# Hybrid decoder step: running sums as 128-row tiles, norm gains applied in the merge, attention first in the merge and loaded during the scan

## What was changed

Five things are changed. The tiles that hold the running sums get 128 rows, the added rows filled with zeros (segm) and ones (segw), in place of 18. The division in the scan becomes one multiply by the inverse norm, in place of four operations that also apply the per-channel gain; the gain is applied in the merge, as a scale of ScalarE's rounding and of VectorE's subtraction. The merge takes the attention first, then the two halves of the mixer. The token buffer hT and the ring of weight slabs live on past the scan: three chunks of attention output and the first two weight slabs of the merge are loaded from the scan's SyncE queue. The scan no longer waits at its end for the stores of the final state, which ScalarE awaits in the merge instead.

```diff
-  v.tensor_copy(S.segw, K.ones[0:2 * GH + 2] ...)
+  v.tensor_copy(S.segw, K.ones ... [P, GROUPS * TT, P])
+  v.tensor_scalar(S.segm, K.ones ... [P, SEG_BUFS * GH, P], 0.0, None, ALU.mult)
...
 scan, SyncE:
+                if n in (8, 16):
+                    W.load(sp, n // 8 - 1)
+                if n in (12, 20, 24):
+                    chunk = slice(CW * ((12, 20, 24).index(n)), CW * ((12, 20, 24).index(n)) + CW)
+                    sp.dma_start(hT[:, :, chunk], A["s_att"].rearrange("k p n -> p k n")[:, :, chunk]).then_inc(K.att_in, 16)
...
-            sp.wait_ge(fin_out, 16 * GROUPS)
...
 scan, VectorE, divide(n):
-                for j in range(4):
-                    k = 136 + 4 * g + j
-                    v.scalar_tensor_tensor(yT[:, n % NOUT, j], yT[:, n % NOUT, j], K.vecs[:, k:k + 1], s, ALU.mult, ALU.mult)\
-                        .then_inc(ynormed, 1)
+                v.tensor_tensor(yT[:, n % NOUT], yT[:, n % NOUT], spreads[:, n % 2, :].unsqueeze(1).to_broadcast([P, 4, P]),
+                                ALU.mult).then_inc(ynormed, 1)
...
-    for w, k0 in (("w_proj_ssm", 0), ("w_proj_ssm", KB), ("w_proj_attn", 0)):
+    for w, k0 in (("w_proj_attn", 0), ("w_proj_ssm", 0), ("w_proj_ssm", KB)):
...
 merge, SyncE:
-            for n in range(3):
-                W.load(sp, n)
+            W.load(sp, 2)
             W.load_stage(sp, "merge")
...
 merge, ScalarE:
             def round_chunk(q):
+                if q < TC:
+                    act.wait_ge(K.att_in, 16 * TC)
+                    nc.scalar.copy(hi[q % 4], chunk(q)).then_inc(hi_done, 1)
+                    return
...
+                for k in range(KB):
+                    r = nc.scalar.activation(hi[q % 4][:, k], raw[:, q % 2, k], ACT.Copy, scale=norm_gain(q, k))
+                r.then_inc(hi_done, 1)
...
-            load(0)
-            load(1)
+            for q in range(2):
+                load(TC + q)
+                round_chunk(q)
+            act.wait_ge(K.store_sem("final_stored"), 16 * GROUPS)
             load_sig(0)
             load_sig(1)
-            for q in range(4):
-                round_chunk(q)
+            round_chunk(2)
+            round_chunk(TC)
...
 merge, VectorE, rest(q):
+                for k in range(KB):
+                    r = v.scalar_tensor_tensor(lo[q % 4][:, k], raw[:, q % 2, k], norm_gain(q, k), hi[q % 4][:, k].bitcast(F32),
+                                               ALU.mult, ALU.subtract)
+                r.then_inc(split, 1)
...
-            for q in range(4):
+            for q in range(TC):
                 rest(q)
...
+                if u == 5:
+                    rest(TC)
```

More of the change, by code:

```diff
@@ L1453, in _ @@
             v.tensor_copy(S.segw[:].rearrange("r g c s -> r (g c) s"),
-                          K.ones[0:2 * GH + 2, :].unsqueeze(1).to_broadcast([2 * GH + 2, GROUPS * TT, P])).then_inc(ones_set, 1)
+                          K.ones[:].unsqueeze(1).to_broadcast([P, GROUPS * TT, P])).then_inc(ones_set, 1)
+            v.tensor_scalar(S.segm[:].rearrange("r i (h l) -> r (i h) l", l=P),
+                            K.ones[:].unsqueeze(1).to_broadcast([P, SEG_BUFS * GH, P]), 0.0, None, ALU.mult).then_inc(ones_set, 1)
             v.tensor_tensor(which[:], K.ident[0:2 * GH, 0:GH], K.ident[0:2 * GH, GH:2 * GH], ALU.add).then_inc(which_set, 1)
             pool.wait_ge(which_set, 1)
+            pool.wait_ge(ones_set, 2)
             for i in range(SEG_BUFS):
@@ L1462, in _ @@
             pool.wait_ge(acs_out, 16)
-            pool.wait_ge(ones_set, 1)
             for t in range(2):
@@ L1713, in sample_norm @@
                 link(v.reciprocal(yrs[:], yrs[:]), sstep, nss)
-                link(v.tensor_tensor(ysum[:], ysum[:], yrs[:].unsqueeze(1).to_broadcast([P, 4, DEC]), ALU.mult), sstep, nss)
-                ng = K.vecs[:, 136 + 4 * g:140 + 4 * g].unsqueeze(2).to_broadcast([P, 4, DEC])
-                link(v.tensor_tensor(S.ysT[:, 4 * g:4 * g + 4, :], ysum[:], ng, ALU.mult), sstep, nss)
+                link(v.tensor_tensor(S.ysT[:, 4 * g:4 * g + 4, :], ysum[:], yrs[:].unsqueeze(1).to_broadcast([P, 4, DEC]), ALU.mult),
+                     sstep, nss)
             dve.wait_ge(acs_ps, 1)
@@ L1743, in _, with scan @@
                         convolve(g + 1, f)
-def scan(K, S):
+def scan(K, S, W, hT):
     nc, A, ps = K.nc, K.A, K.ps
@@ L1769, in scan @@
         ident4 = ctx.enter_context(nc.sbuf_tensor("seg_ident4", [P, 4, P], F32R))
-        fin = sb("fin", [P, GROUPS, 4, P])
+        fin = K.ring[:, 2, :].rearrange("p (g k n) -> p g k n", g=GROUPS, k=4)
         post_in, z_in = ([K.sem(f"{n}_chunk_in{i}") for i in range(NIN)] for n in ("post", "z"))
@@ L1799, in store @@
                 c, g = at(n)
-                sp.wait_ge(ynormed, 4 * n + 4)
+                sp.wait_ge(ynormed, n + 1)
                 sp.dma_start(A["s_ssm"].rearrange("k p n -> p k n")[:, 4 * g:4 * g + 4, P * c:P * c + P],
@@ L2007, in root @@
                 if n >= 2:
-                    act.wait_ge(ynormed, 4 * (n - 1))
+                    act.wait_ge(ynormed, n - 1)
                 a.activation(spreads[:, n % 2], logs[:, n % 2], ACT.Exp, scale=-0.5).then_inc(yinv, 1)
@@ L2064, in divide @@
             def divide(n):
-                g = at(n)[1]
-                s = spreads[:, n % 2, :]
                 dve.wait_ge(yinv, n + 1)
                 dve.wait_ge(ysquared, n + 1)
-                for j in range(4):
-                    k = 136 + 4 * g + j
-                    v.scalar_tensor_tensor(yT[:, n % NOUT, j], yT[:, n % NOUT, j], K.vecs[:, k:k + 1], s, ALU.mult, ALU.mult)\
-                        .then_inc(ynormed, 1)
+                v.tensor_tensor(yT[:, n % NOUT], yT[:, n % NOUT], spreads[:, n % 2, :].unsqueeze(1).to_broadcast([P, 4, P]),
+                                ALU.mult).then_inc(ynormed, 1)
             def advance(n):
@@ L2132, with __init__, make_room @@
 class SplitRing:
-    def __init__(self, K, ctx, kept):
-        nc = K.nc
-        self.nc = nc
+    def __init__(self, K, kept):
+        self.nc = K.nc
         self.slabs, self.span = second_slabs(K.A)
-        self.raw = ctx.enter_context(nc.sbuf_tensor("w_raw", [P, 2, SLAB], F32))
-        self.hi = ctx.enter_context(nc.sbuf_tensor("w_hi", [P, 2, SLAB], F32R))
-        self.lo = ctx.enter_context(nc.sbuf_tensor("w_lo", [P, 2, SLAB], F32R))
+        self.raw = K.ring
         self.landed = [kept("raw_slab_landed0"), kept("raw_slab_landed1")]
         self.hi_done, self.split = kept("w_hi_done"), kept("w_split")
+    def make_room(self, ctx):
+        self.hi = ctx.enter_context(self.nc.sbuf_tensor("w_hi", [P, 2, SLAB], F32R))
+        self.lo = ctx.enter_context(self.nc.sbuf_tensor("w_lo", [P, 2, SLAB], F32R))
     def load(self, eng, n):
@@ L2191, in product, with merge @@
     return mm
-def merge(K, W, merged, x1, h_hi, h_lo):
+def merge(K, W, merged, h_hi, h_lo):
     nc, A, ps = K.nc, K.A, K.ps
@@ L2203, in sb @@
             return ctx.enter_context(nc.sbuf_tensor(name, shape, dt))
[L2204 to L2208, removed]
+        raw, part = sb("m_raw", [P, 2, KB, CW]), sb("m_part", [P, 2, CW])
+        sigs = [K.ring[:, 2, 0:NT], sb("m_sig", [P, NT])[:]]
         hi4, lo4 = sb("m_hi3", [P, KB, CW], F32R), sb("m_lo3", [P, KB, CW], F32R)
@@ L2219, in merge, with parts, chunk, norm_gain @@
         block = ctx.enter_context(nc.Block())
-        def sample_parts(q):
-            return 2 if q % TC == TC - 1 and q // TC < 2 else 1
+        def parts(q):
+            return 2 if q % TC == TC - 1 else 1
+        def chunk(q):
+            return merged[:, :, CW * q:CW * q + CW] if q < TC else raw[:, q % 2]
+        def norm_gain(q, k):
+            return K.vecs[:, 136 + KB * (q // TC - 1) + k:137 + KB * (q // TC - 1) + k]
         @block.sync
         def _(sp):
-            for n in range(3):
-                W.load(sp, n)
+            W.load(sp, 2)
             W.load_stage(sp, "merge")
@@ L2237, in load @@
             def load(q):
-                s, c = q // TC, q % TC
-                if q >= 2:
+                s, c = q // TC - 1, q % TC
+                if q >= TC + 2:
                     act.wait_ge(split, q - 1)
-                w = CW - (DEC if sample_parts(q) == 2 else 0)
-                src = A["s_ssm"][KB * s:KB * s + KB] if s < 2 else A["s_att"]
-                act.dma_start(raw[:, q % 2, :, 0:w], src.rearrange("k p n -> p k n")[:, :, CW * c:CW * c + w])\
+                w = CW - (DEC if parts(q) == 2 else 0)
+                act.dma_start(raw[:, q % 2, :, 0:w], A["s_ssm"][KB * s:KB * s + KB].rearrange("k p n -> p k n")[:, :, CW * c:CW * c + w])\
                     .then_inc(raw_in[q % 2], 16)
@@ L2248, in round_chunk, with load_sig @@
             def round_chunk(q):
-                act.wait_ge(raw_in[q % 2], 16 * sum(sample_parts(m) for m in range(q % 2, q + 1, 2)))
-                nc.scalar.copy(hi[q % 4].rearrange("p k n -> p (k n)"),
```

(70 more changed lines are left out.)

## What the kernel has to compute

```python
# scan, by chunks of 128 tokens, for each of 4 groups of 8 heads
seg = Acs[:, :, :, None] - Acs[:, :, None, :]        # differences of running sums
decay = jnp.exp(jnp.where(tri, seg, -jnp.inf))
...
y = y.reshape(B, L, SSM_INNER) * jax.nn.silu(z)
yg = yg * lax.rsqrt(jnp.mean(yg * yg, axis=-1, keepdims=True) + NORM_EPS)
y = yg.reshape(B, L, SSM_INNER) * norm_g             # per-channel gain
...
merged = (jax.nn.sigmoid(gs) * (y_ssm @ p['w_proj_ssm'])
          + jax.nn.sigmoid(ga) * (y_attn @ p['w_proj_attn']))
x = x + g1 * (merged @ p['w_out'])
```

## The kernel as it stood

| what | value |
| --- | --- |
| time, median of 3 (lowest to highest) | 3120.16 us (3119.28 to 3125.81) |
| profiled execution: its own time, span | 3127.03 us, 3125.2 us |
| busy in the span: TensorE, VectorE, ScalarE, GpSimd | 93%, 50%, 22%, 22% |
| 1650 to 1800 us (scan), TensorE busy, granted clock | 150.00 of 150 us, 1.00 |
| same, VectorE busy | 133.33 us |
| 1860 to 1890 us (scan to merge), TensorE busy, granted clock | 7.22 of 30 us, 0.61 |
| same, DMA share, rate | 0.97, 318 GB/s |
| start to start of the merge-type fp32r matmuls, 128x344, around 2620 us | 0.157 us |

### Its profile

The page is one execution under the profiler, slowest core; times in us unless marked ns, Lnnn a source line. Parts: engine busy times, 40 slices in busy tenths (PEclk is TensorE's granted clock), DMA queues, the critical chain, the costliest instruction groups (busy, mean ns, idle before and its releaser), DMA issues. The chain is left out here.

```text
span 3125.2 us, 39376 instructions
## 1 busy us (share of the span) xinstructions
PE 2897.6 (93%) x15815; PEld 2308.3 (74%) x15815; DVE 1550.4 (50%) x2753; ACT 681.1 (22%) x1321; POOL 685.3 (22%) x445
## 2 busy tenths in 40 slices
PE   7999999989995599999989968998979999999997
PEld 4888566657883466666667748998969889898986
DVE  3323599615552255334358853454564444535356
ACT  3121211126761011111136650001020000000001
POOL 0000610023200120101124432322242223222220
PEclk9999999988996599999989989999989999999998
DMA  6110244410003144324144434323101111111101
GB/s 209 58 41 26 88 142 145 131 51 1 2 2 115 68 139 128 117 88 121 61 138 124 123 121 147 125 99 123 41 28 54 41 41 51 45 41 41 55 28 55
DMA packets 289040, 254.30 MB, mean 81 GB/s; under 512 B 21145, under 2 KB 267281, under 8 KB 288674
## 3 DMA queue, kind: packets, MB, share of 16 engines
q1 hardware_dynamic: 255404, 188.55, 20.2%
q10 hardware_dynamic: 26704, 55.84, 4.8%
q0 software_dynamic: 6752, 7.41, 0.8%
HBM read 186.81 MB, written 65.06 MB: 81 GB/s over the span
## 5 line engine op out<-in xcount | busy, mean ns | idle before, releaser
L2188 PE MATMUL ps<-h_lo,w_hi 128*128 128x344 f32 x1504 | 483.0, 321 | 37.6 <-DVE h_lo L2296 30.8
L2189 PE MATMUL ps<-h_hi,w_hi 128*128 128x344 f32 x1504 | 481.8, 320 | 0.0
L2190 PE MATMUL ps<-h_hi,w_lo 128*128 128x344 f32 x1504 | 481.6, 320 | 0.0
L1499 PE MATMUL ps<-hT,ring 128*128 128x344 f32 x1632 | 476.0, 453 | 0.0
L1499 PEld LDWEIGHTS ps<-hT,ring 128*128 128x128 f32 x1632 | 310.1, 190 | 163.4 <-issue 4.9
L2188 PEld LDWEIGHTS ps<-h_lo,w_hi 128*128 128x128 f32 x1504 | 284.3, 189 | 39.3 <-issue 34.0
L2190 PEld LDWEIGHTS ps<-h_hi,w_lo 128*128 128x128 f32 x1504 | 284.2, 189 | 0.0
L2189 PEld LDWEIGHTS ps<-h_hi,w_hi 128*128 128x128 f32 x1504 | 283.9, 189 | 0.2
L2170 POOL CAST w_hi<-w_raw 128x2048 fp32r<-128x2048 f32 (+1 forms) x50 | 97.2, 1944 | 846.2 <-PE ps L2190 802.6
L465 PE MATMUL ps<-ring,hT 128*128 128x256 f32 (+3 forms) x1152 | 237.8, 369 | 5.9 <-PEq L119 5.9
L2172 POOL TENSOR_TENSOR w_lo<-w_raw,w_hi 128x2048 fp32r<-128x2048 f32 (+1 forms) x50 | 233.7, 4675 | 4.0
(11 more groups left out here) (405 smaller groups left out, 4593.7 us busy)
## 6 DMA issues: line engine op xcount, KB each, us to landing
ring<-in_w_ada SPq DMA_DIRECT2D x24, 1024.0 KB, 7.6
ring<-in_w_in SPq DMA_DIRECT2D x23, 1024.0 KB, 5.8
w_raw<-in_w_ffn_in SPq DMA_DIRECT2D x44, 512.0 KB, 5.1
ring<-in_w_in SPq DMA_DIRECT2D x24, 512.0 KB, 8.4
s_post<-post ACTq DMA_DIRECT2D x24, 512.0 KB, 2.6
post_chunk<-s_post SPq DMA_DIRECT2D x32, 384.0 KB, 4.7
w_raw<-in_w_ffn_out SPq DMA_DIRECT2D x10, 1024.0 KB, 5.0
s_sig<-sig ACTq DMA_DIRECT2D x16, 516.0 KB, 6.8
```

The costliest lines, as they stand in the source:

```text
L1499: a = mm(ps[:, u % 4, 0:CW], w[:, k, P * (i % 2):P * (i % 2) + P], hT[:, k, CW * c:CW * c + CW], start=(k == 0), stop=(k == KB - 1))
L2188: nc.tensor.matmul(out, ah, bl, start=(i == 0), stop=False)
L2189: nc.tensor.matmul(out, ah, bh, start=False, stop=False)
L2190: mm = nc.tensor.matmul(out, al, bh, start=False, stop=(i == len(terms) - 1))
```

## Forecast, written ahead of the run

TensorE was taken to bound the kernel before and after the change. Scan 9 us plus boundary 14.5 us, less 1 us in the merge, gave about 22 us less: 3098 us, range 3080 to 3112 us.

## Timing with the edit

Run time stayed within half a per cent, down by 0.27%.

The changed kernel took 3111.66 us (median of 7 runs, 3107.65 to 3122.24) against 3121.73 us before (7 runs). The estimated ratio is 0.9973, with a 95% interval of 0.9961 to 0.9986; it is not simply the quotient of the two medians, which is 0.9968. The kernel is faster by about 0.3%: 10 us by the medians, 8 by the ratio, where 22 were forecast. The profiled execution of after took 3107.65 us, with a span of 3105.8 us: it is the fastest of the seven, while the profiled execution of before lies 5 us above its median.

A forecast was written before the change was run, and what follows sets the result against it.

The forecast's parts named there:

- The scan, 9 us less forecast: Scan: equal row counts shrink a step by some 0.22 us, and by 0.8 us in the first four; 9 us.
- That four running-sum products need 0.8 us less of TensorE per step: Scan, TensorE: equal row counts end drains at row switches, bringing four products from 1.7 to about 0.9 us a step.
- That GpSimd's fold would hold back most of the gain: Scan: sum_squares needs the fold, whose VectorE and GpSimd operations stay, so a step shrinks by only some 0.22 us.
- the cheaper division leaves the end where it is, since VectorE isn't the bound: Scan: the cheaper division on VectorE does not move the step's end; no gain or loss counted.
- The first four steps: Start of the scan: these steps have no decay_state, so each can shrink by 0.8 us.
- The boundary, 14.5 us forecast: Between scan and merge: first product 9.6 us sooner, not awaiting stores about 2.5, next two chunks 2.5.
- eight gained operations per chunk cost perhaps 1 us at the stage edges: Merge: applying the gains in eight operations per chunk costs perhaps 1 us at the stage edges.
- the way to lose that was named: Five scan transfers delay stores, 6 us each; scan gains nothing; slow gained rests stall TensorE: 3135 us; slower 0.05.

## Review

### Why the prediction was wrong

The change made the kernel faster because two weight slabs and the attention's output are in place when the merge begins. With those loads alone moved back to the head of the merge the kernel took 3127.97 us, 16 us more than the changed kernel's 3111.66, and was slightly slower than before (ratio 1.0013, 1.0003 to 1.0022). The 128-row tiles brought about 10 us more: with 18 rows put back alone the kernel took 3121.69 us. Against both stands the move of the norm gains from the scan to the merge, which cost about 15 us: with the gains alone back in the scan the kernel took 3096.83 us, and in its trace the scan was 6.3 us and the merge 9.7 us shorter. (These sizes are differences of medians; the ratios give 12, 7 and 19 us for the three.)

The forecast was 22 us less, 3098 us, within a range up to 3112; the measured gain was 10 us by the medians. So the time lies just inside the range, but less than half of the forecast gain came. Direction and main cause were right. Two steps failed, both about the norm gains: the one multiply that replaces four divisions in the scan was taken to leave the step's end where it is, and the operations that apply the gains in the merge were priced at 1 us.

- **The scan, 9 us less forecast, 4.9 us less in the trace, and not where it was forecast.** That four running-sum products need 0.8 us less of TensorE per step was right (0.6 us within the four and 0.2 ahead of the first): with GpSimd's fold (the addition of squares that TensorE's sum of squares waits for) moved ahead of its other work, the step fell to TensorE's own 6.86 us, from 7.64 before. The Trainium skill, in "TensorEngine Tiling (Array Packing)", section "Key Properties", says that a change of tiling mode drains TensorE. The spacing in the traces would fit that: products that alternated between 18 and 128 rows started 0.43 us apart, and products of 128 rows only mostly 0.23. That the 18 rows count as another mode no run shows, and the traces show something else of the same size: beside 18 rows each weight load began together with its own product (1724.53 and 1724.54 us), with 128 rows only mostly 0.23 us ahead of it (1809.81 and 1810.04 us), and a weight load takes 0.18 to 0.19 us. That GpSimd's fold would hold back most of the gain was right too: TensorE waited 19.6 us for it in 28 waits.
- **The first step that failed: "the cheaper division leaves the end where it is, since VectorE isn't the bound."** VectorE isn't the bound, but the multiply runs beside weigh (the scaling of the next step's inputs), the first of the three GpSimd operations on which the fold hangs. Beside one multiply of 0.68 us weigh took 1.41 us, beside four short divisions 1.07, and with neither 1.04. The steady step so rose from 7.64 to 7.76 us where 7.42 was forecast: instead of 6 us less, the scan after its first four steps took 2.1 us more. With the divisions and the gains back in the scan, and all else as changed, weigh took 1.07 us, the step 7.51, and the kernel 3096.83 us (ratio 0.9911, 0.9894 to 0.9927). The Trainium skill, in "SBUF — State Buffer", section "Who interferes with whom", says that a VectorE instruction with two inputs in SBUF and a GpSimd instruction that reads SBUF exclude each other, and that issue order decides which of them waits. The traces agree: the multiply had started 0.18 us before weigh, and weigh took 0.37 us more than without it. Of the four short divisions only the first had started ahead of weigh, and it took 0.34 us; the second, behind weigh, took 1.13. The lock itself is not seen in a trace; the stretch is.
- **A wait also has a price of its own.** Where TensorE had stood still for the fold, its sum of squares took 0.55 us to the following group instead of 0.44. So even with weigh at 1.07 us the step came to 7.51, where the forecast's reasoning gives 7.42.
- **The first four steps won 7.0 us instead of about 3.** Of that, 6.2 are in steps 0 and 1 (16.2 against 9.9 us), which ran mostly at the lower clock before. The granted clock stayed at 0.50 for about 16 us with 18 rows, and rose within 6 us with 128. The forecast says nothing of the clock there, so this part of the gain was luck. With 18 rows put back alone these steps took 28.1 us again, as before, and the kernel 3121.69 us (ratio 0.9995, 0.9986 to 1.0005). That is all that the 128 rows brought in the change as it was made: the steady step was 7.76 us with either.
- **The boundary, 14.5 us forecast, about 12 measured.** The first product came 9.5 us after the merge began instead of 17.7 (9.6 forecast as the gain, 8.1 measured), not waiting for the stores gave 1.9 instead of 2.5, and the wait for the next chunks fell from 4.1 to 1.9 us, not by 2.5. The first of these was short because VectorE's first subtraction of a rounded chunk took 6.45 us, not the 4.87 taken over from before. In both kernels GpSimd's subtraction of the first weight slab had started earlier, and VectorE's ended 2.9 us after GpSimd's had ended; now it started 1.0 us behind GpSimd's, before 2.5 us. With the loads back at the head of the merge GpSimd's had ended, and VectorE's took 3.03 us. So the 4.87 seems to have held a wait for GpSimd, which grew.
- **The second step that failed: "eight gained operations per chunk cost perhaps 1 us at the stage edges"; 6.6 were measured.** With the gains applied in the merge, in eight operations per chunk, ScalarE rounds a chunk in 3.9 us and VectorE subtracts it in 4 to 5.7. ScalarE loads over a chunk only once VectorE has subtracted it, so the two take turns: 8.5 us and more per chunk against TensorE's 3.75 us per unit. TensorE stood still twice, 3.4 us at most; with one whole-chunk rounding (2.5 us) and subtraction (3.0 to 4.2 us) again, it didn't.
- **Of the way to lose that was named, one half happened.** The slow gained subtractions did stall TensorE at both stage edges; with 30 us for five transfers and the boundary's 14.5 us off, the 3135 us given for this case leave nothing for those stalls. Early transfers that delay the stores did not: without these transfers in the scan the step was the same 7.76 us.

What stays open: whether the clock rose sooner with 128 rows because of the rows or because the waits at each switch were gone; no run separates the two. Two of the seven runs of the changed kernel took 3117.58 and 3122.24 us at a mean clock of 0.955 and 0.954, against 0.958 to 0.960 in the others, and no trace shows where their clock was low. The merge with the gains back was 9.7 us shorter, more than the 6.6 us of waits. The granted clock, 0.96 after the second edge against 1.00, accounts for about 1.6 us of the rest (0.04 of 40 us). Taking the attention first and dropping the wait for the stores were not tried alone; the 1.9 us of the latter is read from two traces.

### What to carry to other kernels

Before an operation off the critical path is merged into fewer, longer ones, look at what runs beside it on GpSimd and whether that is on the path: here a saving of 2.3 us a step on VectorE lengthened the step by 0.12. Where TensorE gets faster, find the chain that will then end last, and reorder it in the same change: moving one fold ahead of two other operations was worth 22 us on top of the change. When an operation is split by a per-block scale, add up the turns that two engines take on one buffer, not the operations alone.

### What the runs showed of the hardware that was not expected

GpSimd's 128x512 product took 1.41 us beside one VectorE multiply of 128x512 that had started 0.18 us earlier, 1.07 us beside four of 128x128, and 1.04 us with neither. Of the four short ones, the first took 0.34 us, as each did without GpSimd at the end of the scan before (1.14 us for four, which overlap), and the second, behind the GpSimd product, 1.13. In both kernels in which matmuls of 18 rows alternated with ones of 128, TensorE stayed at the lower clock for about 16 us at the start of the scan, busy all the time; in the four with 128 rows it rose within 6 us.
